# Joining LayerNorm statistics of four partition groups in one product, and three more groups of fill transposes at the end

**Profiler page.** One profiled execution on the slowest core, in us unless ns is written; L12 is line 12 of the kernel. 1 busy time (PEld: TensorE's weight loads), 2 busy tenths in 40 slices (PEclk: granted clock), 3 DMA queues, 4 the chain that ended last, 5 costly groups with the idle time before them and its releaser, 6 DMA issues.

```text
span 361.8 us, 5360 instructions; the slowest of 8 cores (359.6 to 361.9 us)
## 1 busy us (share of the span) xinstructions
PE 237.5 (66%) x1999; PEld 143.3 (40%) x1999; DVE 244.3 (68%) x610; ACT 124.9 (35%) x269; POOL 85.8 (24%) x90
## 2 busy tenths in 40 slices
PE   3789999999999999865245646075352253333664
PEld 3447899895997345451012121022020010000332
DVE  2799989476689962758895546976567964454453
ACT  2758437558869811234121100311131210000001
POOL 0000000000040500343227324147432183332500
PEclk9699999999999999965558585569555555555586
DMA  7999999996989998399999999999999999999990
GB/s 188 310 327 328 326 322 331 334 331 214 274 276 306 325 337 301 108 289 322 338 330 334 352 331 339 347 340 329 340 340 313 332 345 340 341 342 327 343 320 26
DMA packets 22490, 111.21 MB, mean 307 GB/s; under 512 B 3088, under 2 KB 3504, under 8 KB 14400
## 3 DMA queue, kind: packets, MB, share of 16 engines
q0 software_dynamic: 10928, 72.37, 59.4%
q1 hardware_dynamic: 11152, 38.33, 32.7%
q10 hardware_dynamic: 384, 0.18, 0.2%
HBM read 110.61 MB, written 0.26 MB: 306 GB/s over the span
## 4 chain that ended last, share of the span: by engine, by line
DMA 40%; PE 30%; DVE 13%; issue 7%; POOL 4%; ACT 2%; SPq 2%; POOLq 0%; DVEq 0%; ACTq 0%
DMA uv<-uv_d,idx 31%; PE ps L454 6%; PE ps L456 6%; PE ps L455 6%; PE ps L651 5%; DMA ring<-wgr_d 5%; PE ps L461 4%; DMA uv<-uv_d,last_idx 4%; POOL uv L438 3%; DVE M L1238 1%; SPq L377 1%; PE ps L588 1%; POOL uv L445 1%; DVE X L1236 1%; SPq L381 1%
## 5 line engine op out<-in xcount | busy, mean ns | idle before, releaser
L651 PE MATMUL ps<-uv,diag 128*32 128x256 f32 x512 | 62.0, 574 | 104.3 <-DVE diag L1466 103.7
L1459 DVE CUSTOM_DVE_ANT_0 junk<-h1dup,uv 128x1024 f32<-128x1024 f32 x64 | 78.4, 1225 | 63.0 <-DMA uv<-uv_d,idx 59.2
L438 POOL DMA_INDIRECT uv<-uv_d,idx x62 | 71.5, 1153 | 138.7 <-PE ps L651 104.9
L651 PEld LDWEIGHTS ps<-uv,diag 128*32 128x32 f32 x512 | 12.9, 134 | 147.9 <-DVE diag L1466 145.5
L1051 ACT ACTIVATE gz<-z 128x1 f32<-128x1 f32 x64 | 12.7, 203 | 130.4 <-DVE z L1459 130.3
L454 PE MATMUL ps<-ht_hi,whi 128*128 128x256 f32 (+1 forms) x128 | 37.0, 289 | 0.5 <-DVE ht_lo L1110 0.5
L456 PE MATMUL ps<-ht_hi,wlo 128*128 128x256 f32 (+1 forms) x128 | 36.5, 285 | 0.0
L455 PE MATMUL ps<-ht_lo,whi 128*128 128x256 f32 (+1 forms) x128 | 36.3, 284 | 0.0
L412 POOL DMA_DIRECT2D wo<-wo_d x8 | 4.4, 578 | 102.7 <-PE ps L456 102.7
L454 PEld LDWEIGHTS ps<-ht_hi,whi 128*128 128x128 f32 x128 | 24.1, 188 | 3.8 <-issue 2.4
L461 PE MATMUL ps<-ring,ht 128*64 128x512 f32 x96 | 24.1, 629 | 0.9 <-DMA ring<-wgr_d 0.9
(11 more groups left out here) (194 smaller groups left out, 410.4 us busy)
## 6 DMA issues: line engine op xcount, KB each, us to landing
ring<-wgl_d SPq DMA_DIRECT2D x16, 512.0 KB, 19.2
ring<-wq_d SPq DMA_DIRECT2D x16, 512.0 KB, 14.2
ring<-wrnn_d SPq DMA_DIRECT2D x12, 512.0 KB, 19.0
ring<-wgr_d SPq DMA_DIRECT2D x8, 512.0 KB, 15.4
ring<-wpa_d SPq DMA_DIRECT2D x8, 512.0 KB, 8.6
wo<-wo_d POOLq DMA_DIRECT2D x8, 512.0 KB, 11.0
ring<-wxp_d SPq DMA_DIRECT2D x4, 512.0 KB, 16.5
ring<-wpb_d SPq DMA_DIRECT2D x4, 512.0 KB, 17.4
```

The lines of the kernel that those rows point to most:

```text
L438: G.indirect_dma_start(uv[j % BUFS][:, :], None, uv_d, bass.IndirectOffsetOnAxis(ap=idx[:, j:j + 1], axis=0))\
L651: last = mm(ps[g * BATCH:(g + 1) * BATCH, bank, 0:GC], stationary, moving[:, g * GC:(g + 1) * GC], start=start, stop=stop)
L1459: V.tensor_tensor_reduce(junk[:, :], h1dup[:, j // BATCH_SLOTS, :], uv[j % BUFS][:, 0:D], 1.0, 0.0, ALU.mult, ALU.add, z[:, j:j + 1]).then ...
```

**Starting point.**

| | us |
|---|---|
| median of 3 runs | 365.13 |
| the profiled execution, its own time | 363.88 |
| its span, slowest core (core 4) | 361.9 |
| its span, fastest core (core 3) | 359.6 |
| busy on core 4: PE, DVE, ACT, POOL | 237.5, 244.3, 124.9, 85.8 |

**Task.**

```python
h = layer_norm(concat([meta, x]), ln_in_g, ln_in_b)
... # rglru_branch, pool_branch, gates -> merged
mix_out = merged @ w_out[l]
h = layer_norm(ALPHA * h + mix_out, ln1_g[l], ln1_b[l])
ids, wts = peer_retrieve(h, w_q[l], sub_keys[l])      # 8 heads x 16 experts per token
z = gelu(einsum("cd,ced->ce", h, expert_u[ids]))
ffn = einsum("ce,ced->cd", wts * z, expert_v[ids])
h = layer_norm(ALPHA * h + ffn, ln2_g[l], ln2_b[l])
```

**Change tried.** A new constant `same` (128 x 128) has a 1 wherever two partitions hold the same token: the sum of the four masks. A new constant `group` (128 x 4) has a 1 at a partition's own group. VectorE now multiplies the 6 numbers of a partition by `group` into `spaced` (4 x 6 numbers, zero outside its own group), and TensorE makes one product of `same` with these 24 columns instead of four products with 6 columns. `group` is cleared and set by five memsets of GpSimd ahead of those of `pick`; `same` is written by one more copy of VectorE, which also waits for `group`. `masks` stays, for `duplicated`. Apart from that, `keep_warm` is called after slots 61, 62 and 63 too, with 6, 3 and 2 transposes.

```diff
+WARM_LAST = {SLOTS - 3: 6, SLOTS - 2: 3, SLOTS - 1: 2}
...
+    same = place("same", [P, P], F32, r)
+    group = place("group", [P, GROUPS], F32, r)
+    spaced = place("spaced", [P, 4, GROUPS, 6], F32, r)
...
-            pool.wait_ge(cleared, 3)
+            G.memset(group[:, :], 0.0).then_inc(cleared, 1)
+            pool.wait_ge(cleared, 4)
+            for g in range(GROUPS):
+                G.memset(group[g * BATCH:(g + 1) * BATCH, g:g + 1], 1.0).then_inc(group_ready, 1)
...
             def collected(n):
                 pe.wait_ge(pst_ready, n + 1)
-                for g in range(GROUPS):
-                    last = mm(ps[:, PST_BANK[n], 6 * g:6 * g + 6], masks[:, g, :], stats[:, n, 0:6], start=True, stop=True)
-                last.then_inc(pst_done, 1)
+                mm(ps[:, PST_BANK[n], 0:6 * GROUPS], same[:, :], spaced[:, n, :, :].rearrange("p g s -> p (g s)"),
+                   start=True, stop=True).then_inc(pst_done, 1)
...
-            pe.wait_ge(mask_ready, GROUPS)
+            pe.wait_ge(mask_ready, GROUPS + 1)
...
                 if SLOTS - 9 < j < SLOTS - 3:
                     keep_warm(WARM[1], WARM_BANK)
+                if j in WARM_LAST:
+                    keep_warm(WARM_LAST[j], WARM_BANK)
...
-            dve.wait_ge(cleared, 3)
+            dve.wait_ge(cleared, 4)
+            dve.wait_ge(group_ready, GROUPS)
             ch.done(V.tensor_tensor(sel4[:, :], sel2[:, 0:BATCH], sel2[:, BATCH:OWN], ALU.add))
             ch.wait()
+            V.tensor_copy(same[:, :].rearrange("p (c t) -> p c t", t=BATCH),
+                          sel4[:, :].unsqueeze(1).to_broadcast([P, GROUPS, BATCH])).then_inc(mask_ready, 1)
...
             def group_stats(n, values):
-                V.bn_stats(stats[:, n, 0:6], values).then_inc(pst_ready, 1)
+                ch.done(V.bn_stats(stats[:, n, 0:6], values))
+                ch.wait()
+                V.tensor_tensor(spaced[:, n, :, :], stats[:, n, 0:6].unsqueeze(1).to_broadcast([P, GROUPS, 6]),
+                                group[:, :].unsqueeze(2).to_broadcast([P, GROUPS, 6]), ALU.mult).then_inc(pst_ready, 1)
```

More of the change, by code:

```diff
@@ L294, in layer @@
         o_done, h1dup_done, h1dup_ready = sem("o_done"), sem("h1dup_done"), sem("h1dup_ready")
+        group_ready = sem("group_ready")
         cleared, pick_ready, mask_ready = sem("cleared"), sem("pick_ready"), sem("mask_ready")
```

**Effect.** The edit hardly moved the run time (-0.47%).

| | before | after |
|---|---|---|
| median of 29 runs each | 365.13 us | 363.45 us |
| ratio of times, 95% interval | | 0.9953 (0.9943 to 0.9963) |
| profiled execution: own time, slowest span | 363.88, 361.9 | 363.3, 360.5 |

The change takes 1.7 us off (1.3 to 2.1 by the interval), just inside the half per cent that was called no change. The forecast was 1.0 us less.

A forecast was written before the change was run, and what follows sets the result against it. Bound by an engine chain to the first gathers, dense transfers and a tail: -0.48 in front, -0.48 in the tail (-1.73 on core 4), +0.47 fill on core 1. It took 1.0 off 365.13, so 364.1 us; own range 363.4 to 364.7.

The forecast's parts named there:

- The join at n = 0: Ahead of the first gathers: one product for four starts the gathers 0.48 us earlier, and their end moves as much.
- the dense stream: Gather transfers from 151 to 350 us, DMA share 0.99 on core 4: an earlier start moves their end as much.
- The join at n = 3: In the tail after slot 63: 0.48 us less at full clock, 1.13 less at half clock.
- n = 1, n = 2 and the setup: Joins beside the gathers and the added memsets and copy before them: all covered by waits, no change in time.
- the tail: After slot 63's v half has landed: 0.48 us less at full clock, 1.73 less on core 4 at half clock.
- the fill's delay on a late core: Transposes after slots 61 to 63 delay slot 63 on late core 1 by 0.47 us.
- the front: The chain of engines up to the first gathers: 0.48 us less, from the join n = 0.
- the rival that has such a core end most executions: A half-clock tail ends most executions: 0.48 + 1.73 = 2.2 us less, 362.9; 14 in 100.
- How that gain divides: Core 4's tail at half clock: 1.73 us less with the clock held, only 1.13 if it stays at half.
- The fill's cost: Transposes after slots 61 to 63: slot 63 no earlier than 2.29 us after slot 61, hidden on core 6.
- That transposes don't hold the clock: In the tail the clock falls as before: 0.48 + 1.13 = 1.6 us less, 363.5; 8 in 100.
- The slower rival: Transposes after slots 61 to 63 meet half clock on a late core: 2.0 us slower there, 367; 4 in 100.

The follow-up runs named there:

- the join alone: Changed kernel without the transposes after slots 61 to 63, the four joins as changed: ratio to before 0.9951 on one chip, 0.9959 on another.
- the placement: Kernel before with the three new tensors placed in SBUF but not used: ratio 0.9987.
- the first join: Only join n = 0 by one product, the others by four, no transposes after slots 61 to 63: ratio to before 0.9977.
- the third chip: Changed kernel run beside three variants with fewer or no transposes between or after the last slots; changed kernel 366.98 us against 368.28 before, ratio 0.9962.
- the double fill: Changed kernel with 12, 6 and 4 transposes after slots 61, 62 and 63 for 6, 3 and 2: ratio to before 0.9974.
- the light fill: Changed kernel with 3, 1 and 1 transposes after slots 61, 62 and 63 for 6, 3 and 2: ratio to before 0.9943, later 0.9963.
- the first chip: Where parts of the change were run one by one against the kernel before: ratios 0.9951, 0.9971, 0.9987 and 0.9977.

**Why the prediction came out as it did.**

- **The join at n = 0** was right in place and size: 0.48 forecast, 0.44 measured on every core. The two records take 0.37 for 0.34; the added operation and its wait are 0.18 and 0.03 to 0.04, as taken. That the dense stream passes the gain on is borne out by the stretch of gathers, equal within its scatter, and by the mean spans. The scatter would hide a loss of 0.2.
- **The join at n = 3** was right at full clock: 3.83 to 3.39, 0.44. At half clock it takes 0.59, where 0.50 was taken.
- **n = 1, n = 2 and the setup at nothing**: no run contradicts it. On core 4 the join n = 1 ends at 161.5, 3.2 us ahead of slot 0's diagonal. The DMA of keys was issued 0.34 later (122.19 for 121.85), for the 0.8 taken. DVE still idled 2.06 us before bn_stats, for 2.19, and bn_stats starts at 137.1 in the mean of the cores before and after. They weren't changed alone.
- **The mis-sized term is the tail**, put at 0.48. I took core 4's half clock for the exception and let its extra gain cancel against the fill's delay on a late core. In the six profiles without the last transposes and with the earlier ones (two of before, and the join alone twice, the placement, the first join), 26 of 48 tails were longer than the full-clock one by over 0.1, and in five of the six the slowest core was among them (chance alone would give some three). The two profiles of before have a mean tail of 4.25 us; the changed kernel has 3.39. So the tail gives 0.86 in the mean, for 0.48 forecast, and with the front 1.30. The mean span fell by 1.32 on the third chip. On a last core at half clock it gives 0.44 + 1.70 = 2.1, nearly the 2.2 of the rival that has such a core end most executions; the measured 1.7 lies between.
- **How that gain divides** was foreseen for a core at half clock: 1.13 of 1.73 for the join, measured 5.09 - 4.06 = 1.03 of 1.70. In the means of the profiles the join alone takes the tail from 4.25 to 3.64, 0.61 of the 0.86. At half clock the old join cost 0.81 more than at full clock and the new one 0.22 more, so that the product shields the tail from the clock even where the clock falls. In device time the fill then adds nothing that can be measured on top of the new join (third chip), while it does on top of the old one (0.9971). The measured 363.45 lies just inside the forecast's own range (363.4 to 364.7): with the tail mis-sized, that is owed to the width of the range and to some luck.
- **The fill's cost** was right in kind, off in size. Slot 63 comes 2.42 to 2.51 after slot 61 where TensorE sets it, for 2.29: three transposes and a slot take 1.05 to 1.13, not 0.95. It held up four of the 16 cores in the two profiles of the changed kernel, one of them the last, by at most 0.36 to 0.63 as bounded by their diagonals; on a late core 0.47 had been taken.
- **The rivals.** That transposes don't hold the clock is refuted. With none between the slots all 16 cores of two profiles stayed at 0.50 as long as TensorE worked; with 8 each the clock rises; with 6, 3 and 2 more at the end none of the 32 tails of four profiles (the double fill's among them) was at half clock. The Trainium skill, in TensorE: Matmul & The Clock Gate, Part 4: PE-mode transpose, says that transposes don't count as activity for the clock; here the measurement decides against it. The slower rival, a fill at half clock on a late core, turned up only in its parts: two cores of the double fill and one in each profile of the light fill came to slot 61 with the clock wholly or partly down, and it was back by slot 63.
- **Open:** the first measurement says 1.7 (1.3 to 2.1), the third chip 1.4 (0.8 to 1.9), the pieces 1.3. The intervals overlap, and the pieces lie at the edge of the first; whether the chips differ in how often their last core is at half clock wasn't tried. The join alone on the first chip came out lower than its pieces (1.36 in the mean span for some 1.0), and so did the first join (0.82 for 0.44); that isn't explained.

**What to carry to other kernels.**

In the tail behind the last transfer, price each TensorE operation at half clock too, and look at that stretch on all cores of several executions: what the slowest core pays there may be no exception, as here, where over half of the cores paid it. Fewer products in a short dependent step were worth more here than a warm clock, as they gain at full clock and lose least when it falls. Filler work needs an upper bound from the latest core, not from the median one: in one profile it lay on the path of just the core that ended last.

**What the runs showed of the hardware.**

Transposes of a constant decide the granted clock in this stretch: 0.50 throughout without them (16 of 16 cores); with them it rose to 1.00, on the latest cores only by slot 62 or 63, and with 6, 3 and 2 or more behind the last slots 32 of 32 tails were at full clock. With only the 8 behind each of slots 56 to 60 it fell again soon enough to lengthen 26 of 48 tails. Three transposes after slot 61 and one each after the next two held it nearly as well as 6, 3 and 2 (tails of 3.48 at most on 16 cores). A product of float32 with 24 columns, two records, takes 0.37 us at full clock and 0.59 at half.
